# Six slots for incoming weights and six for rounded ones, in place of eight and four

### What does this kernel compute?

```python
def expert_block(args):
    xb, e = args
    g = xb @ w_gate[e] + b_gate[e]
    u = xb @ w_up[e] + b_up[e]
    g = jnp.minimum(g, SWIGLU_LIMIT)
    u = jnp.clip(u, -SWIGLU_LIMIT, SWIGLU_LIMIT)
    h = (u + 1) * (g * jax.nn.sigmoid(SWIGLU_ALPHA * g))
    return h @ w_down[e] + b_down[e]
```

### Which lines change?

`RING` goes from 8 to 6 and `HIS` from 4 to 6; the buffer keeps its 12 slots. The phases before the experts keep the places they had, through two new constants. The count of landed transfers per slot, which ScalarE waits for, follows from the new ring: an expert pair has 24 pieces, four in each of six slots, so a slot's semaphore rises by 64 in a pair.

```diff
--- before.py
+++ after.py
@@ -48,8 +48,10 @@
 NE, TOPK = 32, 4
 CAP = 96
 PASSES = -(-TT // CAP)
-RING = 8
-HIS = 4
+
+RING = 6
+HIS = 6
+FIRST_HI, FIRST_HIS = 8, 4
 N_PIECE = 12
 AHEAD = 3
 PIECE = 2048
@@ -416,7 +418,7 @@
             return ring[:, k % SCRATCH, :]
 
         def piece_hi(k):
-            return ring_r[:, RING + k % HIS, :]
+            return ring_r[:, FIRST_HI + k % FIRST_HIS, :]
 
         def piece_lo(k):
             return ring_r[:, k % SCRATCH, :]
@@ -762,7 +764,7 @@
             def square(i):
 
                 act.wait_ge(tile_in[i], 16)
-                act.activation(ring[0:rows(i), RING + HIS - 1, (i % 2) * D:(i % 2 + 1) * D], x_tile[i][0:rows(i), :], ACT.Square,
+                act.activation(ring[0:rows(i), FIRST_HI + FIRST_HIS - 1, (i % 2) * D:(i % 2 + 1) * D], x_tile[i][0:rows(i), :], ACT.Square,
                                accum_out=ssq[0:rows(i), i:i + 1])
                 rms(ssq[0:rows(i), i:i + 1], D).then_inc(rms_ready, 1)
 
@@ -777,8 +779,8 @@
 
             def round_w_in(k):
                 act.wait_ge(*landed(k))
-                if k >= HIS:
-                    act.wait_ge(*piece_done(k - HIS))
+                if k >= FIRST_HIS:
+                    act.wait_ge(*piece_done(k - FIRST_HIS))
                 act.activation(piece_hi(k), piece(k), ACT.Copy).then_inc(w_hi, 1)
 
             act.wait_ge(eps_made, 1)
@@ -1041,10 +1043,10 @@
             act.activation(gT_r[:, 0:T], ps[4][0:96, :], ACT.Copy)
             act.activation(gT_r[:, T:TT], ps[5][0:96, 0:NB], ACT.Copy).then_inc(gT_ready, 1)
 
-            def round_piece(k, p12, p48):
+            def round_piece(k, p12, p_in):
 
                 g = N_FIRST + k
-                act.wait_ge(piece_in[slot_of(k)], p48 + 16 * (k // RING + 1))
+                act.wait_ge(piece_in[slot_of(k)], p_in + 16 * (k // RING + 1))
                 act.wait_ge(pieces_used, p12 + (g - HIS + 1))
                 act.activation(rounded_r(k), ring[:, slot_of(k), :], ACT.Copy).then_inc(hi_ready, 1)
 
@@ -1076,26 +1078,26 @@
                 with act.If(again * CAP < most):
                     with act.Fori(0, NE // 2) as pair:
                         t0 = act.snap(again * NE + pair * 2)
-                        p12, p48 = act.snap(t0 * N_PIECE), act.snap(t0 * 24)
+                        p12, p_in = act.snap(t0 * N_PIECE), act.snap(t0 * 32)
                         t2, t1 = act.snap(t0 * 2), act.snap(t0 + 1)
                         for u in range(2):
                             k = N_PIECE * u
                             rows_of(1 - u, t2 + 2 * u, p12 + (k + N_FIRST), t1 + u)
                             for n in range(3, 8):
-                                round_piece(k + n, p12, p48)
+                                round_piece(k + n, p12, p_in)
                             act.wait_ge(g_ready, t0 + u + 1)
                             act.activation(eS[0:CAP, :], eG[0:CAP, :], ACT.Sigmoid, scale=ALPHA).then_inc(sg_ready, 1)
                             for n in range(8, 11):
-                                round_piece(k + n, p12, p48)
+                                round_piece(k + n, p12, p_in)
                             act.wait_ge(hT_psum2, t0 * 2 + (2 * u + 1))
                             round_blocks(eH, 0, 0, 1).then_inc(hhi_ready, 1)
-                            round_piece(k + 11, p12, p48)
+                            round_piece(k + 11, p12, p_in)
                             act.wait_ge(ex_psum, t0 + u + 2)
                             round_blocks(eX, 6, 0, 2).then_inc(xhi_ready, 1)
                             act.wait_ge(hT_psum2, t0 * 2 + (2 * u + 2))
                             round_blocks(eH, 0, 1, 2).then_inc(hhi_ready, 1)
                             for n in range(12, 15):
-                                round_piece(k + n, p12, p48)
+                                round_piece(k + n, p12, p_in)
             rows_of(1, act.snap(turns * 2), turns * N_PIECE + N_FIRST, turns + 1)
 
             def store(n):
```

### What does the profiler show before the change?

One profiled execution on the slowest core, in us unless ns is written; L12 is line 12 of the kernel. 1 busy time (PEld: TensorE's weight loads), 2 busy tenths in 40 slices (PEclk: granted clock), 3 DMA queues, 4 the chain that ended last, 5 costly groups with the idle time before them and its releaser, 6 DMA issues.

```text
span 1558.1 us, 21411 instructions
## 1 busy us (share of the span) xinstructions
PE 1458.3 (94%) x7175; PEld 1065.6 (68%) x7175; DVE 1269.5 (81%) x1199; ACT 1054.3 (68%) x959; POOL 179.7 (12%) x186
## 2 busy tenths in 40 slices
PE   6999996766999999999999999999999999999993
PEld 5999864644676766767676767676676767676762
DVE  4344466355999999999989999999999999999995
ACT  4445442344777878777877778787777787777775
POOL 3000112043000000000111000000000011000000
PEclk9999997766999999999999999999999999999996
DMA  7311215038899999999999999999999999999994
GB/s 223 116 55 55 68 62 130 35 125 292 312 372 367 371 372 374 363 369 371 366 371 356 375 363 374 365 378 366 371 367 368 370 361 369 360 371 367 380 355 148
DMA packets 170588, 464.78 MB, mean 298 GB/s; under 512 B 14220, under 2 KB 28184, under 8 KB 170280
## 3 DMA queue, kind: packets, MB, share of 16 engines
q1 hardware_dynamic: 157528, 432.03, 75.5%
q0 software_dynamic: 8880, 24.00, 6.6%
q10 hardware_dynamic: 4144, 8.31, 1.6%
HBM read 447.90 MB, written 23.59 MB: 303 GB/s over the span
## 4 chain that ended last, share of the span: by engine, by line
PE 61%; issue 18%; DVE 10%; ACT 5%; DVEq 2%; DMA 2%; POOL 1%; ACTq 1%; SPq 0%; POOLq 0%
PE ps L1684 58%; DVE ring_r L449 6%; PE ps L1687 3%; ACT ring_r L1049 2%; DVEq L1653 2%; ACT reg_a L1062 1%; DVE reg_b L1647 1%; DVE reg_b L1642 1%; DMA reg_x<-in_x_prompt 1%; DMA out_p_n<-reg_x 1%; POOL reg_z L664 0%; DMA acc_rows<-reg_a,pass_tok 0%; ACT ring L1110 0%; ACT L1062 0%; POOL slot_rows L677 0%
## 5 line engine op out<-in xcount | busy, mean ns | idle before, releaser
L1684 PE MATMUL ps<-ring_r,reg_z_r 128*96 128x512 f32 x4608 | 1099.7, 395 | 9.2 <-DVE reg_z_r L1612 7.6
L1684 PEld LDWEIGHTS ps<-ring_r,reg_z_r 128*96 128x96 f32 x4608 | 737.5, 162 | 323.9 <-DVE ring_r L449 12.5
L449 DVE TENSOR_TENSOR ring_r<-ring,ring_r 128x2048 fp32r<-128x2048 f32 x387 | 868.0, 2283 | 83.0 <-ACT ring_r L1049 83.0
L1049 ACT ACTIVATE ring_r<-ring 128x2048 fp32r<-128x2048 f32 x387 | 735.8, 1914 | 166.9 <-PE ps L1684 165.9
L728 POOL DMA_INDIRECT acc_rows<-reg_a,pass_tok x32 | 46.2, 1444 | 1030.1 <-ACT reg_a L1062 896.0
L1684 PE MATMUL ps<-reg_a_r,ring_r 128*128 128x264 f32 (+1 forms) x576 | 110.1, 286 | 0.0
L1684 PE MATMUL ps<-ring_r 128*128 128x256 f32 (+3 forms) x372 | 103.4, 327 | 1.8 <-DVE reg_a_r L1579 1.8
L1068 ACT ACTIVATE reg_z_r<-ps 128x384 fp32r<-128x384 f32 x130 | 58.9, 480 | 56.9 <-PE ps L1687 49.4
L1684 PEld LDWEIGHTS ps<-reg_a_r,ring_r 128*128 128x128 f32 x576 | 90.6, 188 | 2.4 <-issue 2.2
L1684 PEld LDWEIGHTS ps<-ring_r 128*128 128x128 f32 (+1 forms) x372 | 67.4, 183 | 10.6 <-issue 5.4
L689 POOL DMA_INDIRECT reg_a<-xhat_rows,pass_tok x34 | 71.8, 2113 | 20.3 <-issue 18.2
(11 more groups left out here) (318 smaller groups left out, 930.2 us busy)
## 6 DMA issues: line engine op xcount, KB each, us to landing
ring<-in_w_gate SPq DMA_DIRECT2D x131, 1024.0 KB
ring<-in_w_up SPq DMA_DIRECT2D x128, 1024.0 KB
ring<-in_w_down SPq DMA_DIRECT2D x128, 1024.0 KB
ring<-in_w_in SPq DMA_DIRECT2D x9, 1024.0 KB, 6.7
ring<-in_w_out SPq DMA_DIRECT2D x4, 1024.0 KB, 5.2
ring<-in_x_prompt SPq DMA_DIRECT2D x4, 512.0 KB, 8.6
reg_x<-in_x_prompt SPq DMA_DIRECT2D x4, 512.0 KB, 7.6
xhat_rows<-reg_w ACTq DMA_DIRECT2D x4, 512.0 KB, 2.7
```

What stands on the lines that cost most here:

```text
L449: return eng.tensor_tensor(rest_r(k), w, rounded_r(k).bitcast(F32), ALU.subtract)
L1049: act.activation(rounded_r(k), ring[:, slot_of(k), :], ACT.Copy).then_inc(hi_ready, 1)
L1684: return pe.matmul(out, lhsT, rhs, start=start, stop=stop, skip_group_check=True)
```

### How fast was the old version?

| what | value |
|---|---|
| time, median of 3 runs | 1558.82 us (1557.83 to 1561.6) |
| profiled execution, its own time | 1559.85 us |
| its span in the trace | 1558.1 us |
| 900 to 1200 us: TensorE busy | 297.81 us |
| 900 to 1200 us: VectorE busy | 280.01 us |
| 900 to 1200 us: ScalarE busy | 230.79 us |
| 900 to 1200 us: moved by DMA | 370 GB/s, DMA share 1.02 |
| 600 to 1500 us: pieces rounded by ScalarE (L1049) | 302 |
| 1055.75 to 1084.42 us: 124 matmuls on the chain | 28.67 us |

### Did it help?

Change in run time: +6.5%.

The change makes the kernel slower: 1658.82 us (median of 4, 1655.43 to 1663.99) against 1559.99 us, a ratio of 1.0645 with a 95% interval of 1.0626 to 1.0664. That is 98.8 us more, and the time lies above the predicted range.

The account below looks back on a forecast made before the run. The prediction took TensorE to bound the expert loop. It set some 8 us at most to be given back against 32 x 0.3 = 10 us of starving, and forecast 1568 us without writing out the sum, range 1552 to 1606 us.

Parts of the forecast that it names:

- TensorE sets the pace before: Expert loop: TensorE was taken to set the pace, busy for 297.81 of 300 us between 900 and 1200 us.
- a larger store of rounded pieces can give back some 8 us at most: Expert loop: a larger lead of rounded pieces can remove TensorE's waits for VectorE, worth some 8 us of the loop.
- The loss comes from the room for transfers: Expert loop: the change takes room for transfers; lumps and slow transfers starve TensorE, 10 us in all.
- slower had the largest chance: Whole kernel: slower by over 0.3% got chance 0.50, within 0.3% 0.35, faster by over 0.3% 0.15.
- A transfer takes 5.2 us: Expert loop: a slot's round is transfer 5.2, rounding 1.91, rest 2.28 and matmuls 2.8 us, 12.2 us in all.
- 5.7 us are left: Expert loop: slack for everything uneven when a slot takes 12.2 us of the 17.9 us of six pieces.
- The swing of the rate: Expert-loop transfers: rate swings from 410 to 286 GB/s, 2.6 or 3.7 us a piece; four slow pieces lose about 3 us.
- The piece is due when TensorE comes to it: Expert loop: a slot must go round within six pieces, 17.9 us, including the 12 matmuls of its piece.
- 4 us of lumps: Expert loop: VectorE's and ScalarE's other work between pieces comes in lumps of about 4 us.
- TensorE starves now and then: Expert loop: TensorE lacks work by about 0.3 us of an expert in the mean, 32 x 0.3 = 10 us.
- 7 us of lumps and slow transfers: Expert loop: lumps and slow transfers together take 7 us against 5.7 us of slack, so TensorE starves now and then.

### Why was the prediction wrong?

The prediction was 1568 us, with a range up to 1606 us; the kernel took 1658.82 us, 6.45% more than before. The main cause: with six slots a weight transfer is issued when the piece six places ahead has been used, in place of eight, and the last transfer of w_up, now in flight beside the gather and the adding scatter of rows, then lands too late. With the eight slots kept and only the issue put off by two pieces the kernel took 1671.62 us; with six slots and nearly all rows left out of the gather and the scatter it took 1558.59 us, as long as the kernel before.

- **TensorE sets the pace before, and a larger store of rounded pieces can give back some 8 us at most.** TensorE's idle time in the loop before was 10.0 us, so the first held and the bound nearly. That the larger store gives anything back was not seen. With six incoming slots and only four rounded ones the time was 1663.71 us against 1658.82, and the intervals of the two ratios overlap. With six and six and few rows, where the loss is gone, TensorE waited for VectorE 11.7 + 9.3 us from 600 to 1500 us, against 8.0 + 5.7 us before.
- **The loss comes from the room for transfers.** This held as a mechanism, and its direction was right: slower had the largest chance.
- **A transfer takes 5.2 us, so a slot goes round in 12.2 of the 17.9 us that six pieces take, and 5.7 us are left.** The 5.2 us are the term that failed. They came from a transfer ahead of the expert loop. In the loop the last transfer of w_up takes 8.9 us in the median, and 10.08 us in one expert that was followed wait by wait, from 1005 to 1023 us; without the rows it takes 5.45 us. The swing of the rate was in the prediction, but as 3 us over four pieces; this single transfer takes some 4 us more.
- **The piece is due when TensorE comes to it.** In the trace more hangs on it. Rounding the last piece of w_up is ahead of the sigmoid on ScalarE, the gated product follows on VectorE, and TensorE transposes that product before it uses the piece. After the landing 7.1 us pass there until the transposes, in place of 4.2 us of rounding and rest; the prediction had these 2.9 us among its 4 us of lumps. In the expert followed the slack of 5.7 us loses 4.9 us to the transfer, 2.9 us to the work behind the landing, and 0.8 us because TensorE has 14.3 us of work and not 17.9 - 2.8 = 15.1 us. That leaves -2.9 us, and TensorE stood for 3.0 us. A run that moved this piece behind the activation took 1666.37 us, but the same move cost the kernel before 62 us, so the share of this step was not measured apart.
- **TensorE starves now and then, 0.3 us for each expert, 10 us in all.** The prediction set 7 us of lumps and slow transfers against 5.7 us of slack and took them to meet only now and then, for which it gave no row. They meet in every expert, as the same piece is late each time: 23 waits for the gated product in the 22.9 experts from 600 to 1500 us. Its shortfall of 1.3 us in each of 32 experts would have been 42 us; measured were 98.8/32 = 3.1 us for each. Over the loop TensorE was idle for 83.1 us against 10.0 before and busy for 1171.1 us against 1146.4: 73 and 25 of the 98 us.
- **TensorE's clock was not in the sum.** After the 3 us wait of that expert the granted clock was 0.50, the level of 1.2 GHz, from 1025 to 1027 us, and 12 matmuls took 4.56 us, against 3.00 us for 12 at full clock. In the loop the clock fell like this again and again, each time behind a wait of 2.0 to 3.0 us for the gated product; TensorE was busy at 0.50 for 48 us in all, and from 380 us to the loop's end in the kernel before for none. At full clock the work of these 48 us would take 24 us (an estimate from the granted clock), so nearly all of the 25 us of further busy time.
- **The threshold.** With the issue put off by one piece only, the kernel took 1565.66 us, 0.5% more than before. The last transfer of w_up took 5.1 to 9.8 us there. With the same 7.1 us behind it that is up to 16.9 us, against some 17.1 us of work that TensorE then has (an estimate: 14.3 us and one piece more, 2.8 us). So the time seems to hang on whether this transfer meets its deadline; the prediction had a small mean loss in place of such a step.

The Trainium skill's page "DMA: Bandwidth & Descriptors" says, in "Issuing engines are not separate DMA queues", that transfers started by different engines run on the same 16 DMA engines and interleave. The runs agree: the last transfer of w_up, issued by SyncE, went from 8.9 us down to 5.45 us in the median when the rows that GpSimd moves were left out.

### What carries over to other kernels?

Count the slots of a prefetch ring (buffers that transfers fill ahead of use) by the slowest transfer of the loop and not by the mean: take its time from issue to landing from the loop itself, beside all other traffic, and set it against the time from its issue until the first instruction that waits for it, also by the order of an engine's program. Look which piece falls beside the other traffic: here slow transfers were there before the change as well, but on pieces that could wait. An engine's idle time off the path, here ScalarE's 130 us of waiting for a rounded slot, is no reason to move buffer room to it, if the room comes from transfers that happen to be just early enough. Putting off the issue by one piece, without touching the buffer, shows in one run whether a ring has a piece of slack left.

### What did the runs show of the hardware?

- Row traffic of 4.70 MB beside 95.97 MB of weights lengthened the 1 MB transfers in flight beside it and right behind it from about 5 us to between 7 and 9 us in the median; with nearly all rows left out they took about 5 us. The gather took 9.1 us and the adding scatter 6.8 us to land (medians, 900 to 1200 us).
- A DMA share near 1 did not tell the rate: in windows of 3 us of the kernel before it was 1.00 at 304 GB/s (1036 to 1039 us) and 1.03 at 412 GB/s (1012 to 1015 us).
- Waiting begets waiting: a 3 us wait of TensorE frees no slots, and some us later the DMA engines moved 18 GB/s for 2 us, in the same expert in which TensorE ran at half its clock.
